# Sliding attention's far-edge blocks in one score bank, masked by a select on GpSimd after the exponential; a query job's two copies spread around an exponential

**Trace summary.** How to read it: one execution, slowest core, us unless ns; L and a number is a source line. 1 busy time by engine, 2 the same in 40 slices (tenths; PEclk the granted TensorE clock), 3 DMA queues, 4 the chain that set the end, 5 groups by cost and what they waited for, 6 DMA issues and landing times.

```text
span 1088.4 us, 27718 instructions; the slowest of 8 cores (1084.7 to 1088.4 us)
## 1 busy us (share of the span) xinstructions
PE 1046.2 (96%) x9556; PEld 620.1 (57%) x9556; DVE 550.4 (51%) x1145; ACT 681.1 (63%) x1320; POOL 283.0 (26%) x335
## 2 busy tenths in 40 slices
PE   3999999999999999999999999999999999999997
PEld 1467766665666666666666566666554444444443
DVE  4754664544555554456454456756432333722237
ACT  3856778888787888877888866787761112311123
POOL 1300325050553240272604072453124000000000
PEclk9999999999999999999999999999999999999999
DMA  8982200021200201240210008120436916800006
GB/s 272 268 142 35 53 20 8 27 45 39 49 22 22 46 22 27 45 76 26 35 34 7 21 16 147 41 50 17 113 81 152 192 28 153 285 26 1 1 1 232
DMA packets 56318, 78.23 MB, mean 72 GB/s; under 512 B 21400, under 2 KB 40888, under 8 KB 55544
## 3 DMA queue, kind: packets, MB, share of 16 engines
q1 hardware_dynamic: 46392, 50.62, 15.9%
q0 software_dynamic: 9792, 25.84, 14.5%
HBM read 81.31 MB, written 16.78 MB: 90 GB/s over the span
## 4 chain that ended last, share of the span: by engine, by line
PE 91%; DMA 2%; issue 2%; ACT 2%; DVE 1%; POOL 1%; SPq 0%; DVEq 0%; POOLq 0%; ACTq 0%
PE psb L703 20%; PE psb L512 20%; PE psb L596 14%; PE psb L624 9%; PE psb L478 9%; PE psb L673 5%; PE psb L499 5%; PE psb L487 3%; PE psb L599 2%; DMA s_wraw<-w_att 1%; PE psb L585 1%; PE psb L618 1%; PE psb L601 1%; DMA s_xt<-x 1%; ACT s_Q L728 1%
## 5 line engine op out<-in xcount | busy, mean ns | idle before, releaser
L786 ACT ACTIVATE s_Pb<-psb 128x512 bf16<-128x512 f32 (+1 forms) x928 | 492.1, 582 | 147.5 <-PE psb L596 56.1
L624 PEld LDWEIGHTS psb<-s_V,s_Pb 128*128 128x128 bf16 x3296 | 196.4, 97 | 126.6 <-issue 16.3
L512 PE MATMUL psb<-s_hT,s_wc 128*128 128x512 bf16 x1024 | 263.4, 379 | 0.0
L624 PE MATMUL psb<-s_V,s_Pb 128*128 128x65 bf16 x3296 | 239.8, 193 | 8.5 <-ACT s_Pb L786 5.3
L596 PE MATMUL psb<-s_Q,s_KS 102*128 102x512 bf16 (+3 forms) x576 | 192.0, 345 | 0.0
L1127 POOL TENSOR_TENSOR s_prod<-s_O_st,s_coef 128x768 f32<-128x768 f32 x64 | 96.3, 1505 | 279.6 <-DVE s_coef L998 279.6
L512 PEld LDWEIGHTS psb<-s_hT,s_wc 128*128 128x128 bf16 x1024 | 94.4, 97 | 80.3 <-issue 0.7
L478 PE MATMUL psb<-s_hT,s_wa 128*128 128x512 bf16 x512 | 129.4, 386 | 1.1 <-DVE s_hT L914 1.1
L703 PE MATMUL psb<-s_hT,s_wt 128*128 128x512 bf16 x512 | 120.9, 379 | 0.1
L596 PE MATMUL psb<-s_Q,s_KW 102*128 102x384 bf16 (+2 forms) x384 | 100.0, 287 | 0.6 <-issue 0.6
L987 DVE COPY s_O_st<-psb 128x260 f32<-128x260 f32 x128 | 54.5, 425 | 82.8 <-PE psb L624 81.3
(11 more groups left out here) (125 smaller groups left out, 1366.7 us busy)
## 6 DMA issues: line engine op xcount, KB each, us to landing
s_xt<-x SPq DMA_DIRECT2D x16, 512.0 KB, 13.1
s_wc<-w_conv POOLq DMA_DIRECT2D x32, 256.0 KB, 7.5
s_wt<-w_tail POOLq DMA_DIRECT2D x16, 512.0 KB, 17.7
s_xr<-x SPq DMA_DIRECT2D x16, 512.0 KB, 6.4
out<-s_os SPq DMA_DIRECT2D x15, 512.0 KB, 4.1
s_wa<-w_att POOLq DMA_DIRECT2D x11, 512.0 KB, 6.8
scr_a<-s_oas SPq DMA_DIRECT2D x32, 128.0 KB, 1.8
scr_b<-s_obt SPq DMA_DIRECT2D x16, 256.0 KB, 2.5
```

The costliest lines, as they stand in the source:

```text
L512: mm = tensor.matmul(bank[:, :], wc[s][:, k, :], hT[:, k, tcols(j.b)], start=(k == 0), stop=(k == 7))
L624: mm = tensor.matmul(acc[:, i * 65:(i + 1) * 65], P[:, at:at + 128], V2s[s.g % 2][:, p.kt, vb, :], start=(s.first and p.off == 0 and i == ...
L786: scalar.activation(P[:, 0:s.width], bank[:, 0:s.width], AF.Exp).then_inc(s_exp, 1)
```

**Starting point.**

| what | value |
|---|---|
| time, median of 3 runs | 1089.45 us (1089.33 to 1089.75) |
| the profiled execution: time, span of its slowest core | 1089.45 us, 1088.4 us |
| TensorE matmuls busy | 1046.2 us (96%) |
| ScalarE busy | 681.1 us (63%) |
| VectorE busy | 550.4 us (51%) |
| GpSimd busy | 283.0 us (26%) |
| exponentials | 928, 582 ns each |
| value products idle for exponentials | 5.3 us in all |
| store of the combined tile, issue to landing | median 3.1 us, longest 38.1 us |

**Computes.**

```python
D, T, heads, groups, head dim = 1024, 2048, 16, 4, 64; window 512; 8 batch rows, one per core

h = rmsnorm(x); proj = h @ w_in            # conv inputs, queries, 6 K/V sets, gates
conv:  y_a = (b * (conv3(c * h_a)) * silu(z_a)) @ w_proj_a
attention, per head, with ALiBi distance penalties, three softmaxes:
  compressed: over 127 compressed key blocks; their weights rank 32 blocks of 64 keys
  selected:   over the keys of the 8 best blocks, key <= query
  sliding:    s_w = q k - slope * (t - key);  mask (t - key >= 0) & (t - key < 512)
              p_w = exp(masked s_w) / sum;    o_w = p_w v
  o = g0 * o_cmp + g1 * o_slc + g2 * o_win
y_b = (o * silu(z_b)) @ w_proj_b
out = rmsnorm(x + (sig(m0) * y_a + sig(m1) * y_b) @ w_out)
```

**Patch.** In the segments with G % 4 > 0 the four far-edge blocks of a head become one step of their own, the first of the unit, without a mask on TensorE. ScalarE writes its exponentials to one of two new tiles; GpSimd zeroes the masked part by a select in place; TensorE's value products of this step come last in the unit, seven steps behind its scores. The four other steps hold the remaining blocks. GpSimd makes the select of head i just before unit i of its combine. In ScalarE's order the second copy of a query job follows the next exponential. The triangle and its load are gone.

```diff
-    c["tri"] = np.where(k > t, 0.0, NEG).astype(np.float32)
...
-Step = namedtuple("Step", "n kind G g tg hl pieces width first last c w acc before")
+Step = namedtuple("Step", "n kind G g tg hl pieces width lead first last c w acc before low pv at")
...
+    def add_sliding(seg, G, hl):
+
+        nonlocal w, masked
+        acc, base = w % 2, n
+        step(seg, "w", G, hl, [(-4, 0, 0), (-3, 1, 1), (-2, 2, 2), (-1, 3, 3)], True, False, True, acc, masked, base + 4, base + 7)
+        for pos, spans in enumerate(([(-1, 0, 2), (3, 3, 3)], [(0, 0, 3)], [(-2, 0, 1), (2, 2, 3)], [(-3, 0, 0), (1, 1, 3)])):
+            step(seg, "w", G, hl, spans, False, pos == 0, False, acc, None, n - 1, n + 2)
+        held[acc] = ("w", w)
+        w += 1
+        masked += 1
...
-            add(G, "w", G, hl, [(-1,), (0,), (-4, 1), (-3, 2), (-2, 3)] if tg else [(0,), (1, 3), (2,)])
+            if tg:
+                add_sliding(G, G, hl)
+            else:
+                add(G, "w", G, hl, [(0,), (1, 3), (2,)])
...
+VALUES = {}
+for _s in sorted(STEPS, key=lambda q: q.pv):
+    VALUES.setdefault(_s.at, []).append(_s)
...
+    Pls = [ar("Pl%d" % i, [128, 512], BF16) for i in range(2)]
...
-                if lo:
-                    mm = tensor.matmul(bank[:, c1 - 128:c1], ident[:, :], tri[:, :], start=False, stop=True)
         mm.then_inc(s_S, 1)
+
+    def probs(s):
+
+        return Pbs[s.n % 4] if s.low is None else Pls[s.low % 2]
 
     def pe_pv(s):
         tensor.wait_ge(s_exp, s.n + 1)
-        P, acc = Pbs[s.n % 4], PS[3 + s.acc]
+        if s.low is not None:
+            tensor.wait_ge(s_low, s.low + 1)
+        P, acc = probs(s), PS[3 + s.acc]
...
         for s in STEPS:
+            if s.n >= 3 and STEPS[s.n - 3].low is not None:
+                tensor.wait_ge(s_exp, s.n - 2)
...
             for _ in range(QUOTA[s.n] - (16 if s.n == 0 else 0)):
                 next(dense)
-            if s.n >= 2:
-                pe_pv(STEPS[s.n - 2])
...
+            for v in VALUES.get(s.n, ()):
+                pe_pv(v)
...
     def act_attention():
-        pos = 0
+        pos, second = 0, None
         for s in STEPS:
 
             scalar.wait_ge(s_S, s.n + 1)
-            P, bank = Pbs[s.n % 4], PS[s.n % 3]
+            P, bank = probs(s), PS[s.n % 3]
             scalar.activation(P[:, 0:s.width], bank[:, 0:s.width], AF.Exp).then_inc(s_exp, 1)
+            if second is not None:
+                act_query(second, 1)
+                second = None
             while pos < len(DENSE) and DENSE[pos].n < s.n:
-                act_job(DENSE[pos])
+                if DENSE[pos].kind == "Q":
+                    scalar.wait_ge(s_job, DENSE[pos].k + 1)
+                    act_query(DENSE[pos], 0)
+                    second = DENSE[pos]
+                else:
+                    act_job(DENSE[pos])
                 pos += 1
...
-    def pool_combine(G):
+    def pool_low(G, hl):
+        s = [q for q in SEGS[G] if q.low is not None and q.hl == hl][0]
+        P = probs(s).rearrange("p (i t) -> p i t", i=4)
+        gpsimd.wait_ge(s_exp, s.n + 1)
+        gpsimd.affine_select(out=P, in_=P, pattern=[[0, 4], [-1, 128]], compare_op=ALU.is_gt, fill=0.0, base=0,
+                             channel_multiplier=1).then_inc(s_low, 1)
+
+    def pool_combine(G, low=None):
         O_st, tg = O_sts[G % 3], G % 4
-        gpsimd.wait_ge(s_cf3, G + 1)
         for i in range(4):
+            if low is not None:
+                pool_low(low, i)
+            if i == 0:
+                gpsimd.wait_ge(s_cf3, G + 1)
...
-                pool_combine(G - 1)
+                pool_combine(G - 1, G if G % 4 else None)
```

More of the change, by code:

```diff
@@ L36, in _consts @@
     c["ident"] = np.eye(128, dtype=np.float32)
-    k = np.arange(128)[:, None]
-    t = np.arange(128)[None, :]
-    c["tri"] = np.where(k > t, 0.0, NEG).astype(np.float32)
     tt = np.arange(T)
@@ L93, in _consts @@
     return {n: np.ascontiguousarray(a).astype(ml_dtypes.bfloat16) for n, a in c.items()}
-_CONST_SHAPES = {"ident": [128, 128], "tri": [128, 128], "qfix": [32, 4, T], "kaug_s": [64, T], "kaug_w": [64, T],
+_CONST_SHAPES = {"ident": [128, 128], "qfix": [32, 4, T], "kaug_s": [64, T], "kaug_w": [64, T],
                  "kaug_c": [64, 4, NG * 128], "stair": [32, T], "qal": [6, NH, T], "vcc": [128, NG, 33],
@@ L120, in _plan_steps, with step @@
 def _plan_steps():
-    segs, n, c, w = {}, 0, 0, 0
+    segs, n, c, w, masked = {}, 0, 0, 0, 0
     held = {}
-    def step(seg, kind, G, hl, rs, first, last, acc):
+    def step(seg, kind, G, hl, spans, lead, first, last, acc, low, pv, at):
         nonlocal n
@@ L129, in step @@
         pieces, off = [], 0
-        for r in rs:
-            lo, hi = (0, 3) if kind == "c" else (max(0, r), min(3, r + 4) if kind == "w" else 3)
+        for r, lo, hi in spans:
             pieces.append(Piece(4 * tg + r, r, lo, hi, off))
@@ L134, in step @@
         segs.setdefault(seg, []).append(
-            Step(n, kind, G, G // 4, tg, hl, tuple(pieces), off, first, last, c, w, acc, held.get(acc) if first else None))
+            Step(n, kind, G, G // 4, tg, hl, tuple(pieces), off, lead, first, last, c, w, acc,
+                 held.get(acc) if first else None, low, pv, at))
         n += 1
-        if last:
-            held[acc] = (kind, c if kind == "c" else w)
     def compressed(seg, G, hl, acc):
         nonlocal c
-        step(seg, "c", G, hl, (0,), True, True, acc)
+        step(seg, "c", G, hl, ((0, 0, 3),), True, True, True, acc, None, n, n + 2)
+        held[acc] = ("c", c)
         c += 1
@@ L149, in add @@
         for pos, rs in enumerate(banks):
-            step(seg, kind, G, hl, rs, pos == 0, pos == len(banks) - 1, acc)
+            step(seg, kind, G, hl, [(r, max(0, r), 3) for r in rs], pos == 0, pos == 0, pos == len(banks) - 1, acc, None, n, n + 2)
             if nxt is not None and pos == (0 if len(banks) == 3 else 2):
                 compressed(seg, nxt, hl, 1 - acc)
+        held[acc] = (kind, w)
         w += 1
+    def add_sliding(seg, G, hl):
[7 more added lines that the diff above has]
+        masked += 1
     for hl in range(4):
@@ L249 @@
         if _s.kind == "w" and _s.last:
-            _at = max(_s.n + 2, JOB["n", _s.G, 0].n + 1) if _s.tg else _s.n + 2
+            _at = max(_s.at, JOB["n", _s.G, 0].n + 1) if _s.tg else _s.at
             assert _at < [q.n for q in SEGS[_seg] if q.kind == "s" and q.hl == _s.hl][0]
             SELS.setdefault(_at, []).append(_s)
+VALUES = {}
+for _s in sorted(STEPS, key=lambda q: q.pv):
+    VALUES.setdefault(_s.at, []).append(_s)
+assert [s.pv for n in sorted(VALUES) for s in VALUES[n]] == list(range(N_STEPS)) and max(VALUES) == N_STEPS + 1
 TAIL = [(half, cp, 2 * half + i, 2 * cp + e) for half in range(2) for cp in range(4) for i in range(2) for e in range(2)]
@@ L304, in build_nc @@
     at_M1 = place["at"]
-    tri = ar("tri", [128, 128], BF16)
     gates = ar("gates", [128, 16, 48], F32)
@@ L409, in build_nc @@
     s_pb, s_pbe, s_cm, s_hid, s_c2, s_kcv = [sem(n) for n in ("pebias_mm", "pebias", "cmp_mm", "cmp_hid", "cmp2_mm", "KCVC")]
-    s_S, s_exp, s_pv, s_O = [sem(n) for n in ("scores", "exp", "pv", "O_unit")]
+    s_S, s_exp, s_low, s_pv, s_O = [sem(n) for n in ("scores", "exp", "low_masked", "pv", "O_unit")]
     s_oc, s_r1, s_r2, s_ci, s_im = [sem(n) for n in ("O_cmp", "csum", "crecip", "cimp", "impacc")]
@@ L586, in pe_scores @@
         else:
-            if s.kind == "s" and s.first:
+            if s.kind == "s" and s.lead:
                 tensor.wait_ge(s_nq, 4 * s.G + s.hl + 1)
@@ L590, in pe_scores @@
             for p in s.pieces:
-                k0, lo = p.kt * 128, s.kind == "w" and 0 <= p.r + 4 <= 3
+                k0 = p.kt * 128
                 c0, c1, t0, t1 = p.off, p.off + 128 * (p.hi - p.lo + 1), q0 + 128 * p.lo, q0 + 128 * (p.hi + 1)
@@ L595, in pe_scores @@
                 if t1 > t0 + d:
-                    mm = tensor.matmul(bank[:, c0 + d:c1], K[0:102, k0:k0 + 128], Q[0:102, s.hl, t0 + d:t1], start=True, stop=not lo)
+                    mm = tensor.matmul(bank[:, c0 + d:c1], K[0:102, k0:k0 + 128], Q[0:102, s.hl, t0 + d:t1], start=True, stop=True)
                 if up:
                     mm = tensor.matmul(bank[:, c0:c0 + 128], K[:, k0:k0 + 128], Q[:, s.hl, t0:t0 + 128], start=True, stop=True)
-                if lo:
-                    mm = tensor.matmul(bank[:, c1 - 128:c1], ident[:, :], tri[:, :], start=False, stop=True)
         mm.then_inc(s_S, 1)
+    def probs(s):
+        return Pbs[s.n % 4] if s.low is None else Pls[s.low % 2]
     def pe_pv(s):
         tensor.wait_ge(s_exp, s.n + 1)
-        P, acc = Pbs[s.n % 4], PS[3 + s.acc]
+        if s.low is not None:
+            tensor.wait_ge(s_low, s.low + 1)
+        P, acc = probs(s), PS[3 + s.acc]
         if s.before:
@@ L630, in pe_attention @@
         tensor.wait_ge(l_kcvc, 16 * 2)
-        tensor.wait_ge(l_cst, 16 * 4)
         tensor.wait_ge(l_aug, 16 * 4)
@@ L636, in pe_attention @@
```

(31 more changed lines are left out.)

**Forecast.** TensorE was taken to set the attention stage's time, with GpSimd's pace setting the changed sliding stretches. Eleven segments' 8 us plus segment 13's 15, less 2 to 3 for copies, gave +20.5 us: 1110 us, range 1098 to 1126.

**Outcome.** New time over old: 1.0376, so slower.

The changed kernel takes 1130.07 us (median of 4 runs, 1129.07 to 1132.32); the ratio to the kernel before is 1.0376, with a 95% interval of 1.0363 to 1.039. The profiled execution spans 1128.0 us on its slowest core, where the one before spanned 1088.4 us. In a few executions of the kernel before and of one experiment the cores of a die show a lower granted clock and the time is longer; these are left out of the comparisons, so that the kernel before, measured again beside the experiments, stands at 1088.60 us, the median of six of its eight runs.

The account below looks back on a forecast made before the run.

Parts of the forecast that it names:

- the sign: Whole kernel: slower, chance 0.87; faster by over 0.2%, chance 0.08; within 0.2%, chance 0.05.
- the cause: Sliding attention segments: selects 1 to 3 each queue behind a 4.21 us combine unit on GpSimd, and in-order TensorE waits.
- about 15 us in segment 13: Segment 13: a select behind a combine unit held 12.08 us by a store costs about 15 us by segment's end.
- The stall: Segment 13: TensorE stalls some 13 us, its products due near 665, the next combine unit starting only about 677.4.
- the sum: Whole kernel: 8 + 15, less 2 to 3 for smoother copies, gives +20.5 us, 1110 us.
- the cost of a select: GpSimd, 48 selects over 512 columns: each 0.5 to 1.5 us, likely about 0.75, judged between cast and add.
- 0.7 us for each of eleven other segments, 8 us: The changed segments other than 13: TensorE waiting for selects costs 0.7 us in each of eleven, 8 us.
- the smoother copies: Query jobs: spreading the two copies returns at most 5.3 us of waits for exponentials; 2 to 3 us taken off.
- about 1 us later was expected in segment 5: Segment 5: last select ends at 317.2, its products ran at 316.1 before; segment ends about 1 us later without masks.
- 0 to 1.5 us more slack: Changed segments other than 5 and 13: 0 to 1.5 us more slack than segment 5, so 0.7 us loss each.
- what the masks were worth: Attention on TensorE: 192 mask matmuls removed, each holding it about 0.056 us, 10.7 us.

**Why the prediction had the sign and the cause, and missed the size.**

The prediction was 1110 us, range 1098 to 1126; measured were 1130.07 us.

**The main cause is the one it named.** GpSimd works in order, and in each of the twelve attention segments with masks (of 16 in all) three of the four selects stood behind combine units of the segment before, which take 4.2 us each; TensorE, in order too, waited at the value products that need the selects, 39.9 us in all. With the selects put ahead of the combine units and nothing else changed, that wait is gone and the kernel takes 1083.96 us instead of 1130.07. With no selects at all, the far-edge blocks left unmasked, it takes 1078.54 us. So it is not the select's length (0.63 us median), nor the new order of steps on TensorE, but where the select stands on an engine that is busy 28% of the time.

**Right: one segment holds a third of it.** It expected about 15 us in segment 13, where a combine unit waits for a store that shares the DMA engines with the tail's weight loads. That segment grew by 14.14 us; with the loads issued two segments later it grew by 3.22 us, and the kernel took 1121.46 us. The stall was reckoned well, about 13 us against 12.7. That the segment's total fits as well is in part luck: about 2 us more was added for what follows the stall, but no other wait for a select lies in that segment; about 2.4 us of lower clock, which the sum did not have, stands in their place.

**Right: the cost of a select.** Expected 0.75 us within 0.5 to 1.5 us; the mean is 0.724 us.

**Wrong, and the step that failed: 0.7 us for each of eleven other segments, 8 us.** They grew by 30.2 us together on the slowest core. Segment 15 has 6.5 us of that for a reason that is not a select: it takes 67.4 us on this core, which has a gap of 4.7 us there and a lower clock behind it (the last section has more on the gap), and 60.8 to 61.4 us on the seven others. 23.7 us, or 2.2 us each, is left; it already holds what the smoother copies give back in the same segments (5.4 us with the copies' order changed alone), which the sum took off separately. TensorE's waits for selects were 2.0 to 2.6 us in ten of these segments and 3.9 us in segment 14. The sum for the one segment that was read in full was nearer: about 1 us later was expected in segment 5 and 2.34 us measured. GpSimd began its first combine unit 5.83 us into the segment instead of 5.45, and it took 15.33 us from there to the end of the last select where 14.9 were reckoned (one select took 1.09 us). The larger error was to grant the others "0 to 1.5 us more slack" without reading them: segments 1 and 9 lost as much as segment 5, and segment 14 about twice that, so there was no such slack on the average.

**Not in the sum: what a stall does to the clock.** After the 12.7 us stall the granted clock was 0.78 in the mean over 11 us; at 1.2 instead of 2.4 GHz for part of it that is about 0.22 x 11 = 2.4 us (an estimate from that mean). From 723 to 737 us, where another wait of 2.59 us lies, it was 0.92, and in the 5 us behind the gap of segment 15 it was 0.55. Over the whole run the mean fell from 0.995 to 0.986 on the slowest core, part of it in the idle time itself.

**Mis-sized: what the masks were worth.** The 192 mask matmuls that go were reckoned at 192 x 0.056 = 10.7 us. With no selects and with the copies' new order in it, the kernel is 10.1 us faster than before (1088.60 - 1078.54); the kernel before with nothing changed but the order of the copies is 6.1 us faster, so the masks' removal gives about 4 us (1082.50 - 1078.54). With the selects in it and ahead of the combine units, 1083.96 us, nothing of it is left in the kernel's time, whose slowest core has a gap of 2.5 us that no select makes. In the trace of before the next matmul starts 0.058 us after a mask, so a mask does hold TensorE about that long. The Trainium skill, "TensorE: Matmul & The Clock Gate", section "Wait — 56ns, not 53.3ns?", has 55.6 ns from start to start for matmuls of 128 columns at full clock; the trace agrees within 3 ns. Part of what holds the gain back is ScalarE, in segments where query copies fall into the sliding stretch. ScalarE's timeline in segment 2 of the kernel without selects:

```profile
167.02 0.60 ACT L808 ACTIVATE s_Pl<-psb 128x512 bf16<-128x512 f32 x1 [0.47 <-PE psb L611]
...
172.87 1.58 ACT L808 ACTIVATE s_Pb<-psb 128x512 bf16<-128x512 f32 x3
...
178.09 1.09 ACT L808 ACTIVATE s_Pb<-psb 128x512 bf16<-128x512 f32 x2 [0.51 <-PE psb L611]
```

Between 167.02 and 178.09 us ScalarE does not idle once, and a shorter TensorE gains little: that segment is 0.95 us shorter than before, and 1.19 us shorter with the copies' order changed alone. This is a reading of one timeline and not shown by a run: with the selects put first, the same segment is 1.62 us shorter than before. In segments 1, 5 and 9, where the order of the copies alone changes nothing, the masks' removal gives 0.58 to 0.67 us of the 0.9 us reckoned.

**Mis-sized: the copies.** Two to 3 us were granted for spreading a query job's two copies, and 5.3 us at most; made alone in the kernel before, it gives 6.1 us.

**What to carry to other kernels.**

Work moved to an engine that is mostly idle is late by what stands ahead of it in that engine's order, not by its own length: 48 selects of 0.72 us cost 51.5 us behind 4.2 us units and 5.4 us ahead of them. Before moving a mask, write down for every stage when the new instruction can start and when its reader is due, and put the short instruction with a deadline ahead of the long one without. Judge such a slack from each stage's own rows; one stage read in full and the others granted an average made the miss here. Then ask whether the move pays at all: with the selects in the better place the kernel takes 1083.96 us, and with the masks left on TensorE and only the order of the copies changed it takes 1082.50 us.

**What the runs showed of the hardware that was not expected.**

- TensorE's gaps called "issue" in segment 15: 4.7 us on one core of the changed kernel, up to 8.1 us with the tail's weight loads two segments later and up to 2.5 us with the selects put ahead of the combine units, none over 1 us in the kernel before, without selects or with the copies' order changed alone. They decide little of the loss: in the changed kernel the next slowest core, without such a gap, spans 1127.3 us of 1128.0. The DMA records point at instructions that were loaded late. The queues in the 21 us ahead of the 4.7 us gap (793.5 to 814.5 us; DMA in tenths of busy, then packets, MB, share of 16 engines), and the two instruction queues in the gap itself (814.5 to 819.3 us):

```profile
DMA  0002400004699999995999999999959399988999
...
q1 hardware_dynamic: 5087, 2.18, 80.8%
q0 software_dynamic: 103, 0.39, 17.9%
```

```profile
q8 instruction: 1, 0.02, 1.2%
q14 instruction: 1, 0.01, 0.4%
```

  For most of the 15 us ahead of the gap the DMA engines were busy to 90% or more, and no packet of instructions moved; queue q8's packet of 16 KB started at 817.00 us, and TensorE went on at 819.25. Eight gaps of over 1 us lie in segment 15 of the three kernels that have any. In seven of them TensorE goes on 2.2 to 2.5 us after such a packet started, the first on its queue for 20 to 31 us; in the eighth the packet itself took 5.1 us. That the late packet causes the gap is argued from these times; no run was made for it.
- With the selects put ahead of the combine units, VectorE is busy 568.5 us, where it is 554.1 us without selects, on the same work. The group that writes the convolution's output went from 764 to 973 ns in the mean, while GpSimd's combine units fell into other stretches:

```profile
L914 DVE TENSOR_TENSOR s_oas<-s_y,s_sz 128x512 bf16<-128x512 f32 x32 | 24.5, 764 | 7.5 <-DVE s_y L909 7.5
L916 DVE TENSOR_TENSOR s_oas<-s_y,s_sz 128x512 bf16<-128x512 f32 x32 | 31.1, 973 | 7.5 <-DVE s_y L911 7.5
```

  The Trainium skill, "GPSIMD Engine Reference", section "1. Specifications", says that GpSimd's SBUF interfaces are shared with VectorE and contended by VectorE instructions with two SBUF inputs, among others. This group reads two tiles in SBUF, s_y and s_sz, so its longer times fit that; no run here separates it.
